# Two RMSNorm turns of a layer and the down product ahead of them: the last two output blocks made token half by token half, squares summed on TensorE, the next weight split moved behind the first scalings

**Trace summary.** The page is one execution under the profiler, slowest core; times in us unless marked ns, Lnnn a source line. Parts: engine busy times, 40 slices in busy tenths (PEclk is TensorE's granted clock), DMA queues, the critical chain, the costliest instruction groups (busy, mean ns, idle before and its releaser), DMA issues.

```text
span 2424.4 us, 41672 instructions
## 1 busy us (share of the span) xinstructions
PE 2378.1 (98%) x18513; PEld 2313.4 (95%) x18513; DVE 1419.7 (59%) x2319; ACT 659.9 (27%) x915; POOL 224.1 (9%) x244
## 2 busy tenths in 40 slices
PE   7999999999999999999999999999999999999999
PEld 2999999999999999999999999998889999999998
DVE  3786885643743678673368778837455446333333
ACT  3321222423322422122242112125332134212222
POOL 1110110200100211000021101011020002000001
PEclk9999999999999999999999999999999999999999
DMA  8455553321232355543345555433113232323322
GB/s 272 140 168 161 166 176 109 87 72 43 83 89 80 103 158 163 167 131 82 84 118 169 156 175 173 141 100 88 42 54 112 79 96 76 93 74 100 87 75 76
DMA packets 396803, 279.97 MB, mean 115 GB/s; under 512 B 9835, under 2 KB 370771, under 8 KB 396495
## 3 DMA queue, kind: packets, MB, share of 16 engines
q1 hardware_dynamic: 374675, 204.73, 29.6%
q0 software_dynamic: 18432, 67.12, 8.6%
q10 hardware_dynamic: 3515, 5.45, 0.6%
HBM read 273.86 MB, written 3.40 MB: 114 GB/s over the span
## 4 chain that ended last, share of the span: by engine, by line
PE 91%; DVE 6%; ACT 1%; DMA 1%; SPq 0%; issue 0%; POOL 0%; DVEq 0%; ACTq 0%
PE acc L566 82%; PE acc L1006 3%; DVE tmp L1559 2%; PE acc L591 1%; DVE rstd L1530 1%; PE ps_sum L867 1%; DVE w_lo L1448 1%; DVE h_lo L1581 1%; PE ps_sum L893 1%; DMA ada_raw<-in_w_ada 1%; PE acc L619 0%; PE ps_mod L660 0%; PE ps_mod L874 0%; PE ps_misc L836 0%; ACT w_hi L1064 0%; DMA more_raw<-in_w_ada 0%
## 5 line engine op out<-in xcount | busy, mean ns | idle before, releaser
L566 PE MATMUL acc<-h_hi,w_hi 128*128 128x272 f32 x3584 | 1034.1, 289 | 4.0 <-DVE k L1790 3.7
L566 PE MATMUL acc<-h_lo,w_hi 128*128 128x272 f32 x3584 | 1030.1, 287 | 0.0
L566 PE MATMUL acc<-h_hi,w_lo 128*128 128x272 f32 x3584 | 1029.6, 287 | 0.0
L566 PEld LDWEIGHTS acc<-h_hi,w_hi 128*128 128x128 f32 x3584 | 675.8, 189 | 5.8 <-DVE k L1790 4.2
L566 PEld LDWEIGHTS acc<-h_lo,w_hi 128*128 128x128 f32 x3584 | 675.6, 188 | 0.4
L566 PEld LDWEIGHTS acc<-h_hi,w_lo 128*128 128x128 f32 x3584 | 675.6, 189 | 0.0
L1448 DVE TENSOR_TENSOR w_lo<-raw,w_hi 128x2048 fp32r<-128x2048 f32 (+3 forms) x210 | 412.7, 1965 | 257.4 <-ACT w_hi L1064 257.1
L1064 ACT ACTIVATE w_hi<-raw 128x2048 fp32r<-128x2048 f32 (+1 forms) x216 | 359.1, 1662 | 334.7 <-PE acc L566 231.4
L566 PE MATMUL acc<-u_hi,w_hi 128*128 128x272 f32 x1408 | 406.4, 289 | 0.0
L566 PE MATMUL acc<-u_hi,w_lo 128*128 128x272 f32 x1408 | 405.3, 288 | 0.0
L566 PE MATMUL acc<-u_lo,w_hi 128*128 128x272 f32 x1408 | 403.7, 287 | 0.0
(11 more groups left out here) (234 smaller groups left out, 2380.1 us busy)
## 6 DMA issues: line engine op xcount, KB each, us to landing
raw<-in_w_up SPq DMA_DIRECT2D x176, 512.0 KB, 5.1
ada_raw<-in_w_ada POOLq DMA_DIRECT2D x128, 512.0 KB, 4.0
raw<-in_w_in SPq DMA_DIRECT2D x72, 512.0 KB, 4.2
raw<-in_w_down SPq DMA_DIRECT2D x64, 384.0 KB, 4.2
raw<-in_w_down SPq DMA_DIRECT2D x64, 320.0 KB, 3.4
raw<-in_w_o SPq DMA_DIRECT2D x16, 512.0 KB, 4.2
ada_raw<-in_w_ada SPq DMA_DIRECT2D x10, 512.0 KB, 6.4
raw<-in_w_pool_out SPq DMA_DIRECT2D x16, 256.0 KB, 2.8
```

The source lines that it names most:

```text
L566: last = mm(out, ws(a, kk), xs(b, kk), start=(kk == 0 and n == 0), stop=(kk == nk - 1 and n == 2))
```

**Old kernel.**

| what | us |
|---|---|
| median of 3 runs (lowest to highest) | 2428.1 (2427.47 to 2431.21) |
| profiled execution, its own time | 2426.3 |
| its span in the profile | 2424.4 |
| TensorE (PE) busy | 2378.1 (98%) |
| VectorE (DVE) busy | 1419.7 (59%) |
| ScalarE (ACT) busy | 659.9 (27%) |
| GpSimd (POOL) busy | 224.1 (9%) |
| chain that ended last: PE / DVE / ACT / DMA | 91% / 6% / 1% / 1% |

**Task.**

```python
D_MODEL, SEQ, DEC_SEQ, DEPTH, D_FF = 1024, 512, 32, 2, 2816

def rmsnorm(x, g):
    xf = x.astype(F32)
    r = lax.rsqrt(jnp.mean(xf * xf, axis=-1, keepdims=True) + EPS)
    return (xf * r).astype(x.dtype) * g

def swiglu(h, w_up, w_down):
    a, b = jnp.split(h @ w_up, 2, axis=-1)
    return (jax.nn.silu(a) * b) @ w_down

def layer(x, c, ...):
    mod = (jax.nn.silu(c) @ w_ada + b_ada).reshape(B, N_MOD, 1, D)
    h = rmsnorm(x, norm_g[0]) * (1 + mod[:, 1]) + mod[:, 0]
    x = x + 0.5 * mod[:, 2] * swiglu(h, w_up1, w_down1)
    h = rmsnorm(x, norm_g[1]) * (1 + mod[:, 4]) + mod[:, 3]
    z = h @ w_in
    ...                                   # pooling, retention, gates
    x = x + mod[:, 5] * (merged @ w_o)
    h = rmsnorm(x, norm_g[2]) * (1 + mod[:, 7]) + mod[:, 6]
    x = x + 0.5 * mod[:, 8] * swiglu(h, w_up2, w_down2)
    return x, ...
```

**Patch.** In the second half of a feed-forward that is not the last one, output blocks 7 and 8 of the down product are no longer made one after the other with both token halves each. `two_last` makes token half 0 of both, then token half 1 of both, each pair in the two banks of one `acc` pair; VectorE updates `x` for two blocks at once (`update_pair`) and ScalarE squares two blocks at once (`square_two`). GpSimd adds up the squares of the first six blocks only; TensorE adds those of the last two in PSUM (`two_last_sum`): three ones-matmuls for token half 0 and half 1 each, where `column_sum` had two. The split of the next stage's first weight unit, whose buffer block 7's weights hold until its second token half is done, moves: ScalarE's part behind the first root, VectorE's part behind the scaling of the first two feature blocks. The code around it in the diff:

```diff
--- before.py
+++ after.py
@@ -90,7 +90,7 @@
     return tuple(divmod(c, 3 * CHUNKS) for c in range(first, last))
 
 
-LAST_SQUARES = KD + 3 * (KD + 1) + 2 * KD
+LAST_SQUARES = KD + 3 * KD + 2 * KD
 LATE = 3
 
 
@@ -217,6 +217,7 @@
         acted_ok = sem("acted_ok")
         u_ready = sem("u_ready")
         x_squared = sem("x_squared")
+        sixth_done = sem("sixth_done")
         sq_added = sem("sq_added")
         sums_ready = sem("sums_ready")
         root_ok = sem("root_ok")
@@ -452,17 +453,18 @@
                 pool.tensor_tensor(h_lo[:, kk, own], scaled_x(q), h_hi[:, kk, own].bitcast(F32), ALU.subtract)\
                     .then_inc(h_ready[1], 1)
 
-            def add_squares(first):
+            def add_squares(halved, last):
 
                 squared.step(2)
-                for n in range(1, KD - 1):
+                behind = KD - 2 if halved else KD - 1
+                for n in range(1, behind):
                     pool.wait_ge(x_squared, squared.at(n - 1))
                     if n >= 2:
                         pool.wait_ge(sq_added, added.at())
                     pool.tensor_tensor(sq_sum, square_of(0) if n == 1 else sq_sum, square_of(n), ALU.add)\
                         .then_inc(sq_added, 1)
                     added.step()
-                squared.step(KD - 2 if first else KD - 1)
+                squared.step(KD - 1 if last else KD - 2)
 
             def add_outs_squares():
 
@@ -491,7 +493,7 @@
                 if outs:
                     add_outs_squares()
                 else:
-                    add_squares(first)
+                    add_squares(not first and not last, last)
                 if not last:
                     for q in range(1, 2 * KD, 2):
                         odd_h(q)
@@ -585,7 +587,7 @@
                         hs[kk % 2].step()
                         pe.wait_ge(h_ready[kk % 2], hs[kk % 2].at())
                         if kk == 3 and hf == 0 and block_halves[0]:
-                            column_sum(1, 1)
+                            two_last_sum(1)
                         for b in range(2):
                             for n, (c, d) in enumerate(((0, 0), (0, 1), (1, 0))):
                                 last = mm(acc[:, 2 * bank + b, 0:HT], w[c][:, b, kk, :],
@@ -686,12 +688,10 @@
                                      ident[0:2, 0:2], is_transpose=True, start=True, stop=True)
                 last.then_inc(rows_turned, 1)
 
-            def column_sum(part, *hfs, again=False):
+            def column_sum(part, *hfs):
 
                 src = (sq_sum, square_of(KD - 1))[part]
-                if again:
-                    pass
-                elif part == 0:
+                if part == 0:
                     added.step(KD - 2)
                     pe.wait_ge(sq_added, added.at())
                     squares.step(KD - 1)
@@ -703,6 +703,20 @@
                               start=(part == 0), stop=(part == 1))
                     if part == 1:
                         last.then_inc(sums_ready, 1)
+
+            def two_last_sum(hf):
+
+                if hf == 0:
+                    added.step(KD - 3)
+                    squares.step(KD - 2)
+                    pe.wait_ge(sq_added, added.at())
+                    for h in (1, 0):
+                        mm(ps_sum[:, h, 0:HT], const[:, K_ONE:K_ONE + P], sq_sum[:, cols(h)], start=True, stop=False)
+                squares.step()
+                pe.wait_ge(x_squared, squares.at())
+                for b in range(2):
+                    last = mm(ps_sum[:, hf, 0:HT], const[:, K_ONE:K_ONE + P], prod[:, b, hf, :], start=False, stop=(b == 1))
+                last.then_inc(sums_ready, 1)
 
             def outs_sum(hf):
 
@@ -799,6 +813,22 @@
                 take(1)
                 turn_tile(4, 0, KD)
 
+            def two_last(todo, place):
+
+                ws = [w_view(p, "p (k n) -> p k n", HK * P, k=HK) for p in range(2)]
+                for hf in range(2):
+                    take(hf)
+                    for b in range(2):
+                        if hf == 0:
+                            begin_unit()
+                        inside = {6: lambda: two_last_sum(0)} if hf and not b else {}
+                        last = product(acc[:, 2 * hf + b, 0:HT], lambda a, kk: ws[b][a][:, kk, :],
+                                       parts(u_hi, u_lo, hf), HK, None, inside)
+                        if hf and not b:
+                            last.then_inc(sixth_done, 1)
+                    done(hf, last)
+                    mods(todo, place + KD - 2 + hf)
+
             def ffn(todo, last_stage=False):
                 for half in range(2):
                     place = half * (2 * HK + KD) - 4
@@ -812,16 +842,16 @@
                     u_first = u_t.at(1)
                     u_t.step(2 * HK)
                     for n in range(KD):
+                        if half and n == KD - 2 and not last_stage:
+                            two_last(todo, place)
+                            break
                         begin_unit()
                         w = w_view((half + 1 + n) % 2, "p (k n) -> p k n", HK * P, k=HK)
                         take(n % 2)
                         for hf in range(2):
                             inside = {}
                             if half and n == KD - 1 and hf:
-                                inside = {2: lambda: column_sum(0, 0), 3: lambda: column_sum(1, 0),
-                                          6: lambda: column_sum(0, 1, again=True)}
-                                if last_stage:
-                                    inside = {3: first_sums, 5: first_tiles}
+                                inside = {3: first_sums, 5: first_tiles}
                             last = product(acc[:, 2 * (n % 2) + hf, 0:HT], lambda a, kk: w[a][:, kk, :],
                                            parts(u_hi, u_lo, hf), HK,
                                            u_first + hf if n == 0 else None, inside)
@@ -1099,6 +1129,19 @@
                         last = act.activation(part, part, ACT.Identity, bias=coef[:, s, 0, kk, g:g + 1], scale=1.0)
                 last.then_inc(h_rounded, 1)
 
+            sixths, = tallies(1)
+
+            def square_two(hf):
+
+                wait_group(hf)
+                act.wait_ge(acc_free[hf], pairs[hf].at(1))
+                if hf == 0:
+                    act.wait_ge(sq_added, added.at(KD - 3))
+                act.activation(prod[:, :, hf, :], x[:, KD - 2:KD, hf * HT:(hf + 1) * HT], ACT.Square)\
+                    .then_inc(x_squared, 1)
+                if hf:
+                    added.step(KD - 3)
+
             def last_square(hf):
 
                 wait_group(1)
@@ -1130,8 +1173,12 @@
             def turn(s, first=False):
 
                 if not first:
-                    last_square(0)
+                    square_two(0)
                 norm_root(0)
+                if not first:
+                    sixths.step()
+                    act.wait_ge(sixth_done, sixths.at())
+                    split(0)
                 if first:
                     norm_root(1)
                     split(0)
@@ -1141,7 +1188,7 @@
                 for q in (0, 1):
                     round_h(s, q)
                 if not first:
-                    last_square(1)
+                    square_two(1)
                 for q in (2, 3, 4, 5, 6, 7):
                     round_h(s, q)
                 if not first:
@@ -1198,14 +1245,11 @@
                     split(half, W_DOWN)
                     for n in range(KD - half):
                         if half and n == KD - 2 and not last_stage:
-                            wait_group(0)
-                            split(0, SLOT)
-                            square(n, (acc_free[0], pair0.at(1)))
-                            continue
+                            break
                         down_steps(n, n % 2, half == 1)
                         if half and n == 0:
                             act.activation(rstd[:, 0:1], eps, ACT.Sqrt)
-                        if not (half == 1 and last_stage and n >= KD - 2):
+                        if not (half == 1 and n >= KD - 2):
                             split((half + 1 + n) % 2, W_DOWN if n + 2 < KD else SLOT)
 
             def middle():
@@ -1552,7 +1596,7 @@
                 split_second()
                 reciprocal_root(1)
 
-            def make_h(s, half, after=None):
+            def make_h(s, half, after=None, opening=None):
 
                 def scale(q):
                     for a, b, g in own_spans(half):
@@ -1568,6 +1612,8 @@
                     if q >= 4:
                         dve.wait_ge(h_ready[1], odd_t.at(q // 2 - 1))
                     scale(q + 1)
+                    if q == q0 and opening is not None:
+                        opening()
                     if q + 2 < q0 + KD:
                         if q >= 2:
                             dve.wait_ge(h_ready[0], h_t.at())
@@ -1613,11 +1659,9 @@
 
```

(14 more changed lines are left out.)

**Predicted.** TensorE, 98% busy, was taken to bound the kernel. Added to 2428.1 us, 0.7 + 0.9 + about 0.1, or 1.7 us a turn, 5.1 us for three, gave 2433.2 us, between 2428.5 and 2437.5.

**After the run.** New time over old: 1.0028, so close to no change.

The changed kernel takes 2435.2 us against 2428.6 us (medians of ten runs each; the 2428.1 us above is that of the first three): ratio 1.0028, 95% interval 1.0019 to 1.0036, so 6.6 us (4.6 to 8.7) slower. The profiled execution has a span of 2433.5 us (before: 2424.4).

A forecast was written before the change was run, and what follows sets the result against it.

The forecast's parts named there:

- the first two terms of the sum: At each turn behind a feed-forward: TensorE waits 0.7 us for block 8's weights; two more ones-matmuls add 0.9 us.
- TensorE would stop for block 8's weights: Down product, each turn: TensorE asks for these weights after 4.1 us, they are ready at 4.7, wait about 0.7 us.
- two more ones-matmuls: Sums of squares, each turn: six ones-matmuls replace four at 0.47 us each, 0.9 us more of TensorE.
- the wait of 0.92 us before the first new product: Next unit's start: splitting (1.92 us ScalarE, 2.20 us VectorE) fills the last half block's 4.1 us; wait stays 0.92 us.
- the larger update and square: Behind the first new matmul: two-block work delays following h blocks by tenths, second unit's slack returns about as much; about 0.1 us.
- The other side: Each turn: earlier root lets the split overtake the last half block, gaining 0.3 us; 2427.2 us; faster given 0.09.
- the four terms: Each turn: block 8's weights 0.7 us, added ones-matmuls 0.9, unchanged first wait, larger update and square about 0.1.

**Why the prediction was right in direction and short in size.**

The forecast was 2433.2 us, a loss of 5.1 us made of 1.7 us in each of three turns; the kernel took 2435.2 us against 2428.6, a loss of 6.6 us (4.6 to 8.7). The traces show 2.7 us a turn, counted from block 6's update of `x` to the second reciprocal, or 8.2 us for three. So the direction and the first two terms of the sum came out as forecast, and about 1 us a turn is missing from the sum; that the time came so close is in part luck.

The main cause: the next stage's first weight split now waits for block 7's second token half, because that block's weights hold the buffer, and from there a chain of ScalarE and VectorE work of the old length (12.38 us to the second reciprocal, 12.42 before) starts 2.75 us later than it did. The start comes behind three half blocks of products, as before; later by 1.84 us for four ones-matmuls that now stand ahead of it and by 0.94 us for the stop at block 8's weights. The earlier root bought nothing: root and reciprocal left the chain, and the weight rounding (1.93 us), the third scaling and the update and square of two blocks came into it. Four edits to the changed kernel undid the loss: block 8's weights rounded ahead of a square, one of the four ones-matmuls moved behind block 7, GpSimd's first subtraction held back, and the third scaling moved ahead of the split. With them it took 1.0002 of the time before (0.9994 to 1.0011), with the token halves and all six sums kept.

- That TensorE would stop for block 8's weights, about 0.7 us: right. The recorded wait is 0.67 us; with the weights rounded earlier a turn was 0.94 us shorter, which is what the starts of the matmuls around the stop show too (1.19 us for two that otherwise take 0.25).
- That two more ones-matmuls cost 0.9 us of TensorE: the price of one, 0.47 us, was right (0.92 us in the chain for two), but it was counted in the wrong place. What hurts is that four of the six stand ahead of the end of block 7's second half, 1.84 us on the chain. With one of the four moved behind it and TensorE's work unchanged, a turn was 0.44 us shorter; no run moved the other three, whose 1.4 us is read from the chain. With all four edits and all six sums a turn is 0.41 us longer than before the change.
- That the wait of 0.92 us before the first new product would stay as it is: this is the step that failed. It became 1.68 us. The forecast set 1.92 + 2.20 us of splitting against the last half block's 4.1 us and left the third scaling and the first h_lo as they had been. But the third scaling took 0.99 us, since GpSimd's h_lo of the second feature block fell beside VectorE's split. With GpSimd held back the scaling took 0.50 us, the wait fell to 1.16 us and the turn by 0.48. Part of the other 0.24 us is the split itself: 2.20 us was its piece of the chain, and the instruction took 2.29 us. With all four edits the wait was 0.29 us.
- That the larger update and square would delay the following blocks by some tenths and that slack would give it back, about 0.1 us in all: the term was too small. TensorE now waits 0.95 and 0.43 us for the third and fourth feature block, where smaller stalls and the 0.4 us wait for the second unit's weights went away. The first unit took 8.91 us where it took 7.95; 0.46 us of this is one added sum, so the stalls grew by 0.5 us. No run took the two waits away, and with all four edits they are still there (0.89 and 0.43 us).
- The other side, an earlier root that lets the split overtake the last half block, could not come about: VectorE stood 0.48 us idle ahead of the split for `w_hi`, not for the root.

Counted on TensorE, in the first turn, the four terms measured 0.94 + 0.92 + 0.76 + 0.5, or 3.1 us, where 0.7 + 0.9 + 0 + 0.1 had been forecast; from block 6's update to the second unit's first product the traces have 26.68 us before and 29.72 after. About 0.3 us of it came back by the middle stage's first product (41.95 and 44.65 us).

The single edits moved the time by less than its interval, 1.0025 to 1.0028; their prices are read from the traces, where the three turns of one execution agree within 0.06 us, and from the run with all of them.

**What to carry to other kernels.**

Before work is reordered to make one result earlier, look for what else the old order released: here the rounding of the next weights, which had to wait for one block's weights to be done with, began 8.2 us after block 6's update and now begins 15.1 us after it, and the chain behind it set the start. An added operation on the busiest engine costs by its place: ahead of the point that releases the others it is paid on the chain, behind it it may vanish. When a split, a scaling and another engine's subtraction are moved next to each other, price them from rows where they run side by side, not from rows where they ran alone.

**What the runs showed of the hardware that had not been expected.**

VectorE and GpSimd held each other up in some of their instructions. GpSimd's subtraction took 1.62 us when its record began inside VectorE's weight split, and 0.78 us when it was held until after the split; VectorE's scaling that followed took 0.99 us against 0.50. The recorded rows follow one another as turns, the split to 460.4, GpSimd to 461.0, the scaling to 461.3. Not every pair does this: held back, the subtraction ran beside VectorE's update of `x`, which reads `acc` in PSUM, and neither was longer (0.78 us; 1.16 us for four instructions, against 1.15 us in the changed kernel without GpSimd beside them). The Trainium skill, page "SBUF — State Buffer", section "SBUF: two separate sides", says that a VectorE instruction with two inputs in SBUF and a GpSimd instruction that reads SBUF share a port pair, which the first comer keeps for its whole instruction while the other is blocked. This trace agrees, with the numbers above: the split and the scaling read two such tensors, the update of `x` one.

The first products of the middle stage, behind a wait of 1.9 us for `k`, ran at a granted clock that differed from one execution to the next, by itself worth up to 2.7 us at one place. In the kernel before, the 48 products of that unit (chain of waits) took 9.00 us in the first layer and 6.27 us in the second, with a mean granted clock of 0.61 and 1.00 in their first 8 us, so part of the first was at 1.2 GHz and all of the second at 2.4 GHz:

```profile
483.15 9.00 PE acc L566 x48
...
1665.12 6.27 PE acc L566 x48
```

In the changed kernel it was 0.79 at both places (chain of waits):

```profile
485.72 7.80 PE acc L568 x48
...
1672.40 7.79 PE acc L568 x48
```

The sum is nearly the same, 15.3 and 15.6 us, so the clock explains 0.3 us of the difference between these two executions; but with GpSimd held, the first of the two took 6.27 us, so at one place two executions can differ by 2.7 us.
